# Attended values on two column halves of the array, and a 64-column weight load in the recurrence's last level

### What does this kernel compute?

```python
# dsa_mixer: 8 heads of 64, one k and one v shared by the heads
w = jax.nn.softmax(logits, axis=-1)
return jnp.einsum('bthk,btkd->bthd', w, v_sel)

# hgrn2_mixer, one chunk of the recurrence
decay = jnp.exp(jnp.where(causal, diff, -jnp.inf))
scores = jnp.einsum('bhtd,bhsd,bhtsd->bhts', qc, kc, decay)
o = jnp.einsum('bhts,bhsv->bhtv', scores, vc) + ...
```

### Which lines change?

Steps 19 and 20 give the even heads the array's columns 0 to 63 and the odd heads the columns 64 to 127, with 64 columns of weights each. The sums of both lie in one bank instead of two, and one eviction of 128 partitions takes the place of two of 64. The last level of the recurrence loads 64 of the 128 weight columns and evicts 64 rows; the other rows there are masked out (its keep mask selects rows 0 to 63).

```diff
-        def sa_out(dst, tile, par, first):
-
-            r = slice(DH * par, DH * par + DH)
-            a = 1 if tile == 0 else 2
-            return (dst[r, 3072:4096].rearrange("p (a c k t) -> p a c k t", a=a, k=2, t=P)[:, :, :, tile, :],
-                    bank(first, 1024)[r].rearrange("p (a k c t) -> p a k c t", a=a, k=2, t=P)[:, :, par, :, :])
+        def sa_out(dst, tile):
+
+            return dst[:, 3072:4096].rearrange("p (c k t) -> p c k t", k=2, t=P)[:, :, tile, :]
+
+        def sa_sum(tile):
+            return bank((6, 4)[tile]).rearrange("p (c t) -> p c t", t=P)
...
-                    for par in range(2):
-                        last = copy(*sa_out(ahi, i - 19, par, 6 if i == 19 else 4))
-                    last.then_inc(act_step, 1)
+                    copy(sa_out(ahi, i - 19), sa_sum(i - 19)).then_inc(act_step, 1)
...
-                    for par in range(2):
-                        o, s = sa_out(alo, i - 19, par, 6 if i == 19 else 4)
-                        last = lo_of(o, s, sa_out(ahi, i - 19, par, 6)[0])
-                    last.then_inc(dve_step, 1)
+                    lo_of(sa_out(alo, i - 19), sa_sum(i - 19), sa_out(ahi, i - 19)).then_inc(dve_step, 1)
...
+                        rows = 64 if m == 64 else P
+                        acc = wk(HACC, 1024)[0:rows].rearrange("p (a b two m) -> p a b two m", a=8, two=2, m=m)[:, :, :, 1, :]
...
-                    for half in range(2):
-                        last = TE.matmul(bank(6 + half), wk(VD, P), wk(PT0 + half * 512, 512), start=True, stop=True)
+                    for par in range(2):
+                        r = head_rows(par)
+                        last = TE.matmul(bank(6)[r], wk(VD + DH * par, DH), wk(PT0 + par * 512, 512), start=True, stop=True)
...
-                            last = TE.matmul(bank(4 + half), wk(VD + st * P, P), pt, start=st == 0, stop=st == 1)
+                            for par in range(2):
+                                o = bank(4, SEQ, half * SEQ)[head_rows(par)]
+                                last = TE.matmul(o, wk(VD + st * P + DH * par, DH), pt[:, 2 * par:2 * par + 2, :],
+                                                 start=st == 0, stop=st == 1)
...
+                    rows = 64 if m == 64 else P
...
-                        last = TE.matmul(bank(6 if level % 2 == 0 else 4, 64, k * 64).rearrange("p (b m) -> p b m", m=m), xs,
+                        o = bank(6 if level % 2 == 0 else 4, 64, k * 64)[0:rows]
+                        last = TE.matmul(o.rearrange("p (b m) -> p b m", m=m), xs[:, 0:rows],
                                          blocks(xs, m)[:, :, 1, :], start=True, stop=True)
```

More of the change, by code:

```diff
@@ L1133, in mixer @@
                         b = 64 // m
-                        acc = wk(HACC, 1024).rearrange("p (a b two m) -> p a b two m", a=8, two=2, m=m)[:, :, :, 1, :]
-                        V.copy_predicated(acc, blocks(keep, m)[:, :, 1, :].unsqueeze(1).broadcast_to([P, 8, b, m]),
-                                          bank(4 if level % 2 == 0 else 6).rearrange("p (a b m) -> p a b m", a=8, m=m))\
+                        rows = 64 if m == 64 else P
+                        acc = wk(HACC, 1024)[0:rows].rearrange("p (a b two m) -> p a b two m", a=8, two=2, m=m)[:, :, :, 1, :]
+                        V.copy_predicated(acc, blocks(keep[0:rows], m)[:, :, 1, :].unsqueeze(1).broadcast_to([rows, 8, b, m]),
+                                          bank(4 if level % 2 == 0 else 6)[0:rows].rearrange("p (a b m) -> p a b m", a=8, m=m))\
                             .then_inc(dve_step, 1)
```

### What did one profiled run look like?

How to read it: one execution, slowest core, us unless ns; L and a number is a source line. 1 busy time by engine, 2 the same in 40 slices (tenths; PEclk the granted TensorE clock), 3 DMA queues, 4 the chain that set the end, 5 groups by cost and what they waited for, 6 DMA issues and landing times.

```text
span 1589.7 us, 19610 instructions
## 1 busy us (share of the span) xinstructions
PE 1566.8 (99%) x7526; PEld 1294.3 (81%) x7526; DVE 1256.6 (79%) x1442; ACT 1002.1 (63%) x1222; POOL 61.3 (4%) x94
## 2 busy tenths in 40 slices
PE   8999999999999999999999999999999999999997
PEld 7887887888888888888878888888888888888876
DVE  5786878555556677788689899998899899898995
ACT  5656434544446556434487777777777777777774
POOL 3100000100000100000000000000000000000000
PEclk9999999999999999999999999999999999999999
DMA  8444345555555445343699999999999999999990
GB/s 290 140 152 159 133 159 168 183 191 186 185 190 176 142 158 173 125 146 126 252 355 372 382 383 369 384 376 382 382 370 388 364 386 380 376 383 366 395 346 27
DMA packets 212434, 421.24 MB, mean 265 GB/s; under 512 B 16194, under 2 KB 57972, under 8 KB 212340
## 3 DMA queue, kind: packets, MB, share of 16 engines
q1 hardware_dynamic: 207808, 407.69, 72.2%
q0 software_dynamic: 2880, 10.49, 1.7%
q10 hardware_dynamic: 1652, 1.80, 0.3%
HBM read 414.15 MB, written 5.77 MB: 264 GB/s over the span
## 4 chain that ended last, share of the span: by engine, by line
PE 92%; DVE 5%; ACT 1%; issue 1%; DMA 0%; POOL 0%; SPq 0%; POOLq 0%; DVEq 0%; ACTq 0%
PE ps L1511 28%; PE ps L1513 27%; PE ps L1512 27%; DVE wlo L940 2%; PE ps L1741 2%; PE ps L1952 1%; PE ps L1607 1%; PE ps L1568 1%; PE ps L1617 1%; ACT whi L587 1%; DVE arena L1218 0%; PE ps L1718 0%; DVE arena L1213 0%; DMA arena<-in_w_in 0%; PE ps L1921 0%
## 5 line engine op out<-in xcount | busy, mean ns | idle before, releaser
L940 DVE TENSOR_TENSOR wlo<-arena,whi 128x1024 fp32r<-128x1024 f32 x774 | 908.6, 1220 | 145.5 <-ACT whi L587 144.2
L587 ACT ACTIVATE whi<-arena 128x1024 fp32r<-128x1024 f32 x774 | 774.2, 1052 | 203.6 <-PE ps L1513 193.2
L1511 PE MATMUL ps<-whi,ahi 128*128 128x512 f32 (+1 forms) x2040 | 810.5, 397 | 6.2 <-issue 2.4
L1513 PE MATMUL ps<-wlo,ahi 128*128 128x512 f32 (+1 forms) x2040 | 795.8, 390 | 0.0
L1512 PE MATMUL ps<-whi,alo 128*128 128x512 f32 (+1 forms) x2040 | 794.4, 389 | 0.0
L1511 PEld LDWEIGHTS ps<-whi,ahi 128*128 128x128 f32 x2040 | 383.5, 188 | 88.7 <-issue 11.9
L1513 PEld LDWEIGHTS ps<-wlo,ahi 128*128 128x128 f32 x2040 | 383.2, 188 | 81.7
L1512 PEld LDWEIGHTS ps<-whi,alo 128*128 128x128 f32 x2040 | 384.0, 188 | 75.3 <-issue 0.5
L940 DVE TENSOR_TENSOR alo<-ps,ahi 128x512 fp32r<-128x512 f32 (+3 forms) x97 | 65.2, 676 | 39.4 <-ACT ahi L587 37.1
L587 ACT ACTIVATE ahi<-ps 128x512 fp32r<-128x512 f32 (+3 forms) x50 | 29.6, 602 | 65.0 <-PE ps L1846 28.1
L718 ACT ACTIVATE ahi<-ps 128x512 fp32r<-128x512 f32 (+1 forms) x48 | 27.0, 563 | 50.1 <-PE ps L1952 48.6
(11 more groups left out here) (236 smaller groups left out, 747.7 us busy)
## 6 DMA issues: line engine op xcount, KB each, us to landing
arena<-in_moe_wg SPq DMA_DIRECT2D x176, 512.0 KB, 6.0
arena<-in_moe_wu SPq DMA_DIRECT2D x176, 512.0 KB, 5.9
arena<-in_moe_wd SPq DMA_DIRECT2D x176, 512.0 KB, 5.7
arena<-in_w_in SPq DMA_DIRECT2D x112, 512.0 KB, 4.5
arena<-in_w_branch SPq DMA_DIRECT2D x24, 512.0 KB, 4.2
arena<-in_dense_wg SPq DMA_DIRECT2D x22, 512.0 KB, 4.0
arena<-in_dense_wu SPq DMA_DIRECT2D x22, 512.0 KB, 5.0
arena<-in_dense_wd SPq DMA_DIRECT2D x22, 512.0 KB, 4.3
```

Source lines behind the costliest of these rows:

```text
L587: return nc.scalar.activation(dst, src, ACT.Copy)
L940: return V.tensor_tensor(dst, src, hi.bitcast(f32), ALU.subtract)
L1511: TE.matmul(o, ahi[:, sa], whi[:, sw], start=start, stop=False)
L1513: return TE.matmul(o, ahi[:, sa], wlo[:, sw], start=False, stop=stop)
```

### How long did it take before?

| | before |
|---|---|
| median time (3 runs) | 1592.08 us (1591.65 to 1593.02) |
| profiled execution, its own time | 1591.45 us |
| its span | 1589.7 us |
| TensorE busy | 1566.8 us (99%) |
| VectorE busy | 1256.6 us (79%) |
| ScalarE busy | 1002.1 us (63%) |
| chain that ended last | TensorE 92%, VectorE 5%, ScalarE 1%, issue 1% |

### What happened to the run time?

Run time stayed within half a per cent, down by 0.36%.

| | before | after |
|---|---|---|
| median time (11 runs each) | 1591.88 us (1590.28 to 1597.62) | 1586.69 us (1583.09 to 1589.85) |
| ratio of after to before | | 0.9964, 95% interval 0.9954 to 0.9975 |
| profiled execution, its own time | 1591.45 us | 1588.51 us |
| its span | 1589.7 us | 1586.8 us |

The ratio is worth 0.0036 x 1591.88 = 5.7 us (4.0 to 7.3 us). TensorE is still the bound, as the page of the kernel after shows: its span, its part 1 (busy time of each engine) and its part 4 (the chain that ended last).

A forecast was written before the change was run, and what follows sets the result against it. TensorE was taken as the bound, busy for 99% of the span. Attended values (3.9 us) and last level (1.6 us) came off: 1592.1 - 3.9 - 1.6 = 1586.6 us, range 1584.6 to 1589.0.

The forecast's parts named there:

- two terms off: Attended values (steps 19 and 20): about 1.95 us a layer saved; recurrence's last level: 0.8 us a layer saved.
- TensorE bounds the kernel there: Around both changed places TensorE's instructions follow without a gap, so what they lose should come off the end.
- The two halves work at once: Attended values: column halves overlap, as in the sticks' value products, so the change should halve 5.15 to 2.58 us.
- The second half starts one pass, 0.43 us, late: Attended values: a half's two passes are issued together, delaying the second half by 0.43 us; about 3.0 us.
- Both edges of the block cost 0.2 us: Attended values: the block's start costs more (0.27 against 0.21 us); 0.2 us allowed for both edges.
- The last level falls from 1.70 to 0.87 us: Recurrence's last level: 64-column loads give 0.054 us per pass instead of 0.106, saving 0.8 us a layer.
- The wider evictions are off the path: Wider evictions save ScalarE and VectorE about half of their time there, but TensorE doesn't wait for them.
- The rival that was forecast: Halves don't overlap, 20 half-width passes a layer each expose some 0.1 us load: about 1594.5 us; slower: 0.04.

### Why was the prediction right, with two terms off that cancelled?

The kernel became 5.7 us faster (ratio 0.9964, interval 0.9954 to 0.9975; medians 1591.88 and 1586.69 us). The main cause: the products of the even and the odd heads now run at the same time on the two column halves of the array, so the stretch of TensorE over the attended values, from the last dense product ahead to the second one behind, fell from 5.61 to 3.39 us in each of two layers. With both parities put on the same half, and loads, passes and evictions kept, it was 5.97 us, and the whole kernel took 1591.08 us, 0.9998 of the time before (interval 0.9985 to 1.0012): the gain of this block was gone, and its loss of 2 x 0.36 us took up most of the 1.0 us that the last level still saved. The smaller part, 0.51 us a layer, is the recurrence's last level, whose products now load 64 columns of weights instead of 128.

1. *TensorE bounds the kernel there, so what it loses comes off the end.* Right. The two changed blocks of each of two layers saved 2 x (2.22 + 0.51) = 5.46 us in the trace, and the runs show 5.7 us (4.0 to 7.3). The kernel with the attended values alone was 4.3 us faster (2.1 to 6.7), where its blocks saved 4.4 us.

2. *The two halves work at once, read from the stick-breaking mixer, whose alternating value products went twice as fast as one after another.* Right, and it holds for moving blocks of 512 and 256 columns too: 20 half-width passes, which move as many columns as the 12 full-width ones before, took 2.73 us (150.30 to 153.03 us) where those took about 5.15 us. The page "TensorEngine Tiling (Array Packing)" of the Trainium skill (Key Properties) says that different tiles can run their weight loads and matmuls in parallel. The trace agrees: one pass of each half started at 150.30 us.

3. *The second half starts one pass, 0.43 us, late, since a half's two passes are issued together.* This step failed. The first passes of both halves started within 0.01 us of each other, and the first query tile's four passes of 512 columns took 0.91 us in all, about two passes' time. The waiting second pass of one half does not hold up the other half. The kernel before already had a row that says so, at the start of the mixer that the forecast was read from (the timeline of TensorE cut to 0.01 us at 85.40 us):

```profile
85.29 0.33 PE L1674 MATMUL ps<-arena 128*64 128x128 f32 x2
```

Two passes, 0.33 us together, when one lasts 0.32 us: both started at 85.29 us. When the second query tile's eight even passes were all issued ahead of its eight odd ones, some still overlapped: the sixteen took 2.74 us, against 1.82 us in alternation and 3.55 us with both parities on one half. So work of the other half starts ahead of work that was issued before it, but only about four passes ahead there.

4. *Both edges of the block cost 0.2 us.* Too little: the block and its edges took 3.39 us, less the 0.46 us that two dense products need between their starts, 2.93 us, which is 0.35 us over the 2.58 us of perfect halves. The start that never came late (0.43 us) outweighs this: the block and its edges were sized 3.2 us and took 2.93 us, so it saved 2.22 us a layer and not 1.95 us.

5. *The last level falls from 1.70 to 0.87 us, since its 128-column weight load set the pace.* The mechanism was right and the term was mis-sized: 0.51 us a layer instead of 0.8. With the same 64 moving columns a pass took 0.106 us with 128 columns of weights and 0.059 us with 64. The block took 1.07 us, of which 16 x 0.059 = 0.94 us are this pace; the forecast had 0.87 us, and nothing for the edges. These cost about 0.25 us: 0.13 us inside the block, the way in, which took 0.32 us instead of 0.23, and the first dense product behind it, which took 0.34 instead of 0.31 us up to the next. That the pace came near the forecast 0.054 us is in part luck: in the row that it was read from two halves took turns, each with 128 moving columns, so it does not show what loads cost in one half. With 128-column loads put back in this level alone, the way in was 0.22 us again. With both parities of the attended values on one half the way into their block stayed 0.31 us, so the edge belongs to the switch between full width and half width and not to the overlap. The same page of the Trainium skill (Key Properties) says that changing the tiling mode drains TensorE. The 0.09 us on the way in would fit that; no run here shows that they are a drain.

6. *The wider evictions are off the path.* Right: one eviction of 128 partitions took 598 ns on ScalarE where one of 64 took 592, so half as many do the same work, but TensorE waited for them neither before nor after.

Sum: 3.9 + 1.6 = 5.5 us were forecast, 4.4 + 1.0 came. Over the two layers the attended values saved 0.5 us more and the level 0.6 us less than forecast, and these hid each other: that the total came out so close is luck. The rival that was forecast, halves that don't overlap and 20 passes that each expose their load by 0.1 us, would have cost 2 us a layer. The kernel with both parities on one half has no overlap, and its block cost 0.36 us more than the old one: its passes of 256 columns still started every 0.216 us, half of the 0.43 us of 512 columns, so no load was exposed and the loss is at the edges.

### What carries over to other kernels?

Where an f32 product needs only 64 output rows, give two such products the two column halves of the array, and alternate the halves in the order of issue: here that took 2.22 us off 5.61, and 0.92 us of it were lost when the eight passes of one half were issued ahead of the eight of the other. Count the switch into and out of half width for every block: it cost about 0.35 us at the attended values, and in the recurrence's last level about 0.25 us of the 0.76 us that the shorter loads alone would have saved. Read such a step from distances between starts in the trace, since a total of 0.4% that comes out as forecast can hide two wrong terms.

### What was not expected of the hardware?

- Passes of the second half started with those of the first and not behind them (within 0.01 us); and with eight even passes issued ahead of eight odd ones, the first odd pass started beside the fifth even one, ahead of three even passes that were issued before it (2.74 us for the 16 passes, 1.82 us in alternation). What limits this is open.
- Entering a half-width block cost 0.09 us more than entering a full-width one (0.32 against 0.23 us), whether or not its halves overlapped.
- The granted clock over the routing of the experts, over 30 us with a wait of 0.61 us of TensorE in both, was 0.89 in the profiled run of the kernel before and 0.77 in that of the kernel after, which also waited 0.99 us further on: 3.6 us of full clock apart.
